# Channel sums moved to GpSimd, expert input products paired and refills halved, and the last expert added by row groups, in a decoder layer with a mixture of experts

**Profile.** One profiled execution on the slowest core, in us unless ns is written; L12 is line 12 of the kernel. 1 busy time (PEld: TensorE's weight loads), 2 busy tenths in 40 slices (PEclk: granted clock), 3 DMA queues, 4 the chain that ended last, 5 costly groups with the idle time before them and its releaser, 6 DMA issues.

```text
span 778.6 us, 10225 instructions
## 1 busy us (share of the span) xinstructions
PE 729.2 (94%) x4207; PEld 439.6 (56%) x4207; DVE 236.0 (30%) x566; ACT 126.3 (16%) x249; POOL 15.2 (2%) x35
## 2 busy tenths in 40 slices
PE   8999999999999999999999999999999689879995
PEld 7859944588888884544445344444443434343452
DVE  3446399561405013561112112211211111111111
ACT  3424001134214010310111101001101000000011
POOL 1112000000000000000000000000000000000000
PEclk9999999999999999999999999999999899989999
DMA  8982244363332682699999999999999999999994
GB/s 304 387 294 78 81 166 154 122 199 120 109 109 109 274 373 109 227 374 409 411 405 407 429 428 428 427 426 428 428 426 428 426 428 426 428 427 429 427 427 167
DMA packets 37807, 246.29 MB, mean 316 GB/s; under 512 B 4435, under 2 KB 6656, under 8 KB 25474
## 3 DMA queue, kind: packets, MB, share of 16 engines
q1 hardware_dynamic: 35362, 245.47, 77.7%
q10 hardware_dynamic: 2400, 0.17, 0.2%
HBM read 244.58 MB, written 1.05 MB: 315 GB/s over the span
## 4 chain that ended last, share of the span: by engine, by line
PE 78%; DMA 18%; ACT 1%; DVE 1%; issue 1%; POOL 0%; SPq 0%; DVEq 0%; POOLq 0%
PE ps L1321 18%; PE ps L1567 14%; PE ps L1333 9%; PE ps L1584 8%; DMA ring<-in_w_exp_out_dram 6%; DMA ring<-in_w_exp_in_dram 6%; DMA arena<-in_w_exp_in_dram 6%; PE ps L1345 5%; PE ps L1545 5%; PE ps L1622 5%; PE ps L1493 4%; PE ps L1599 3%; PE ps L1364 2%; PE ps L1617 2%; PE ps L1279 1%; ACT arena L720 1%
## 5 line engine op out<-in xcount | busy, mean ns | idle before, releaser
L1321 PE MATMUL ps<-xs_hT,ring 128*128 128x256 f32 x640 | 140.8, 380 | 0.2 <-DVE xs_hT L782 0.2
L1321 PEld LDWEIGHTS ps<-xs_hT,ring 128*128 128x128 f32 x640 | 120.8, 190 | 17.5 <-issue 1.6
L1567 PE MATMUL ps<-ring,arena 128*64 128x512 f32 x352 | 81.9, 613 | 1.7 <-DMA ring<-in_w_exp_in_dram 1.7
L1333 PE MATMUL ps<-ring,xs_hT 128*128 128x512 f32 x160 | 69.2, 592 | 0.0
L1567 PEld LDWEIGHTS ps<-ring,arena 128*64 128x64 f32 x352 | 28.3, 135 | 51.8 <-issue 49.3
L1207 DVE TENSOR_TENSOR arena<-arena,ps 128x256 f32<-128x256 f32 x20 | 12.2, 609 | 138.8 <-ACT arena L713 138.8
L1545 PEld LDWEIGHTS ps<-causal,arena 128*128 128x128 f32 x416 | 47.6, 192 | 8.6 <-issue 8.6
L1333 PEld LDWEIGHTS ps<-ring,xs_hT 128*128 128x128 f32 x160 | 30.2, 190 | 36.9 <-issue 36.8
L1567 PE MATMUL ps<-arena 128*64 128x512 f32 x208 | 49.1, 613 | 1.8 <-DVE level_mask L1233 0.9
L1545 PE MATMUL ps<-causal,arena 128*128 128x128 f32 x416 | 50.0, 278 | 0.0
L1622 PE MATMUL ps<-level_mask,chunk_keep 128*128 128x512 f32 x104 | 48.1, 605 | 1.0 <-DVE level_mask L1233 1.0
(11 more groups left out here) (240 smaller groups left out, 609.9 us busy)
## 6 DMA issues: line engine op xcount, KB each, us to landing
ring<-in_w_exp_in_dram SPq DMA_DIRECT2D x35, 2048.0 KB, 35.1
arena<-in_w_exp_in_dram SPq DMA_DIRECT2D x23, 2048.0 KB, 33.8
ring<-in_w_exp_out_dram SPq DMA_DIRECT2D x17, 2048.0 KB, 36.7
ring<-in_w_in_dram SPq DMA_DIRECT2D x14, 2048.0 KB, 10.5
arena<-in_w_exp_out_dram SPq DMA_DIRECT2D x12, 2048.0 KB, 35.0
xs_hT<-in_w_exp_in_dram SPq DMA_DIRECT2D x6, 2048.0 KB, 34.0
ring<-in_w_out_dram SPq DMA_DIRECT2D x2, 2048.0 KB, 7.7
xs_hT<-in_w_exp_out_dram SPq DMA_DIRECT2D x2, 2048.0 KB, 36.8
```

The source lines that it names most:

```text
L1321: last = mm(o[:, c * S2:(c + 1) * S2], w[:, k, c * P:(c + 1) * P], hT[:, k, :], start=k == 0, stop=k == KD - 1)
L1333: last = mm(o[:, a * W:(a + 1) * W], hT[:, k, a * P:(a + 1) * P], w[:, k, :], start=k == 0, stop=k == KD - 1)
L1567: last = mm(ps[f * CAP:(f + 1) * CAP, 6 + n % 2, :].rearrange("p (g q b) -> p g q b", g=2, b=2), xg[:, k, at_slot:at_slot + CAP], high_col ...
```

**Old kernel.**

| what | value |
|---|---|
| median of 3 runs | 781.8 us |
| the profiled execution: time, span | 780.3 us, 778.6 us |
| busy, share of the span | PE 94%, DVE 30%, ACT 16%, POOL 2% |
| HBM read | 244.58 MB |
| moved in 340 to 360, 360 to 380 us | 375, 427 GB/s |
| moved in 380 to 400, 400 to 420, 420 to 440 us | 397, 400, 430 GB/s |
| moved in each window of 40 us from 480 to 760 us | 427 or 428 GB/s |
| PE waiting for the ACT copy at L720 in the experts | 12.0 us in 20 waits |
| a GpSimd (POOL) tensor_tensor of 128x512 at L544 | 1328 ns |
| DVE idle before L920, the first use of the mean | 14.69 us |
| last input products (L1599): 32 small products | 1.93 us |
| one `keep_busy` ahead of them (L1279) | 1.60 us |

**Reference program.**

```python
def conformer_conv(a, b, w_dw, b_dw, ln_g, ln_b):
...
    uf = u.astype(jnp.float32) + b_dw.astype(jnp.float32)
    mu = jnp.mean(uf, axis=-1, keepdims=True)
    var = jnp.mean(jnp.square(uf - mu), axis=-1, keepdims=True)
    uf = (uf - mu) * lax.rsqrt(var + LN_EPS) * ln_g.astype(jnp.float32) + ln_b.astype(jnp.float32)
    return jax.nn.silu(uf).astype(a.dtype)

def hierarchical_moe(h, w_coarse, b_coarse, w_fine, b_fine, w_exp_in, w_exp_out):
...
    y = jnp.zeros(t.shape, jnp.float32)
    for e in range(N_EXPERTS):
        gate, up = jnp.split(t @ w_exp_in[e], 2, axis=-1)
        y = y + combine[:, e:e + 1] * ((jax.nn.silu(gate) * up) @ w_exp_out[e]).astype(jnp.float32)
    return y.astype(h.dtype).reshape(B, S, D)
```

**Change tried.** The change has five parts. (1) GpSimd adds the four channel groups to one, for the mean and for the squares, and TensorE then does one product with the ones in place of four; the variance's product moves behind the first half of the next gate unit. (2) The first two experts of each block do their input products one behind the other, and only then their output products; the order of the loads (`USES`) follows. (3) The turn of the first expert's product is done between the two halves of the second expert's input product, and the second expert's turn ahead of the next gather. (4) The load into the eleventh slot, and the first two refills, are issued in two halves of 1 MB, each as soon as its half of the slot is free. (5) The last expert's result is kept apart, as four row groups of 32 partitions by 256 columns; the rest of its block is scattered between the two halves of its input product, and it is then added alone by eight products of 32 rows and 256 columns.

```diff
+    USES = []
+    for b in BLOCKS:
+        n = len(USES) // EXP
+        USES += [(n, 0), (n, 1), (n + 1, 0), (n + 1, 1), (n, 2)]
+        for i in range(2, len(b)):
+            USES += [(n + i - 1, 2), (n + i, 0), (n + i, 1)]
+        USES.append((n + len(b) - 1, 2))
+    THIRD = {use: i for i, use in enumerate(USES)}
...
+            for third in range(GROUPS * EXP + 1):
+                if EXP <= third < GROUPS * EXP:
+                    sp.wait_ge(s_full, LAST_UNIT[NMIX - NSLOT + third - EXP] + 1)
+                load_use(third, USES[third][0])
...
+            def load_half(third, expert, half, landed_there):
+                k = slice(half * CB // 2, (half + 1) * CB // 2)
+                sp.dma_start(third_rows(third)[:, k, :], third_of(expert, USES[third][1])[:, k, :]).then_inc(landed_there, 16)
+
+
+            sp.wait_ge(s_scat, TT)
+            load_half(SLOTS - 1, USES[SLOTS - 1][0], 0, landed_more[1])
 
             sp.wait_ge(s_few, 1)
             n_most = sp.value_load(few[0:1, 0:1], min_val=0, max_val=SEQ)
             with sp.If(n_most <= CAP):
-                for third in range(GROUPS * EXP + 1, E * EXP):
-                    n, part = third // EXP, third % EXP
-                    if n == FIXED and part == 0:
+                expert = {n: n for n in range(FIXED)}
+                load_half(SLOTS - 1, USES[SLOTS - 1][0], 1, landed_more[1])
+                for third in range(SLOTS, E * EXP):
+                    n = USES[third][0]
+                    if n == FIXED and n not in expert:
                         sp.wait_ge(s_order, 1)
-                    if n >= FIXED and part == 0:
-                        expert = place_in_order(n)
-                    if third < SLOTS:
-                        sp.wait_ge(s_scat, TT)
+                    if n not in expert:
+                        expert[n] = place_in_order(n)
+                    if third < SLOTS + HALVED:
+                        sp.wait_ge(s_half_used, third - SLOTS + 1)
+                        load_half(third, expert[n], 0, landed_half[third - SLOTS])
+                    n_used, part_used = USES[third - SLOTS]
+                    sp.wait_ge(s_in_used[part_used] if part_used < 2 else s_out_used, n_used + 1)
+                    if third < SLOTS + HALVED:
+                        load_half(third, expert[n], 1, third_sem(third)[0])
                     else:
-                        n_used, part_used = (third - SLOTS) // EXP, (third - SLOTS) % EXP
-                        sp.wait_ge(s_in_used[part_used] if part_used < 2 else s_out_used, n_used + 1)
-                    load_third(n if n < FIXED else expert, part, third_rows(third), third_sem(third)[0],
-                               last=third == E * EXP - 1)
+                        load_use(third, expert[n])
...
+            for n, (x, ready) in enumerate(((c_acc, (s_taps, TAPS * CB)), (c_sig, (s_csq, 1)))):
+                pool.wait_ge(*ready)
+                if n:
+                    pool.wait_ge(s_mean_ps, 1)
+                nc.gpsimd.tensor_tensor(c_pair, x[:, 0:2, :], x[:, 2:4, :], ALU.add).then_inc(s_cpair, 1)
+                pool.wait_ge(s_cpair, n + 1)
+                nc.gpsimd.tensor_tensor(c_sum, c_pair[:, 0, :], c_pair[:, 1, :], ALU.add).then_inc(s_csum, 1)
...
+                        if i != 1:
+                            silu(n, width)
                         if i == 0:
                             act.wait_ge(s_GwT_ps, q + 1)
                             nc.scalar.activation(wplaceT, bank(4)[:, 0:S2], ACT.Copy).then_inc(s_GwT, 1)
+                            if q == len(BLOCKS) - 1:
+                                act.wait_ge(s_fourT_ps, 1)
+                                nc.scalar.activation(fourT, bank(5)[:, 0:S2], ACT.Copy).then_inc(s_fourT, 1)
                         if width == CAP:
-                            act.wait_ge(s_T_ps, highs + 1)
                             highs += 1
-                            nc.scalar.activation(e_actT, bank(b)[:, 0:FH].rearrange("p (f t) -> p f t", f=2), ACT.Copy)\
-                                .then_inc(s_T, 1)
-                        act.wait_ge(s_out_used, n + 1)
-                        if width == CAP:
-                            nc.scalar.activation(y_sb[mine, 512:1024], bank(b)[CAP:2 * CAP, :], ACT.Copy).then_inc(s_Ya, 1)
-                        else:
-                            nc.scalar.activation(y_sb[mine, 512:768], ps[2 * LOW:3 * LOW, b, 256:512], ACT.Copy)
-                            nc.scalar.activation(y_sb[mine, 768:1024], ps[3 * LOW:4 * LOW, b, 256:512], ACT.Copy)\
-                                .then_inc(s_Ya, 1)
+                            product_T(n, highs)
+                        if i == 0:
+                            silu(n + 1, members[1][1])
+                        right_columns(n, width, at_slot)
...
+                        v.tensor_copy(y_last[0:CAP, :], bank(b)[0:CAP, 256:512]).then_inc(s_Yv, 1)
...
+            def over_channels(n, done):
+
+                pe.wait_ge(s_csum, n + 1)
+                mm(bank(6)[:, 0:S2], ones[:], c_sum, start=True, stop=True).then_inc(done, 1)
...
             cols_by_tokens(9, 9, (0,))
-            pe.wait_ge(s_taps, TAPS * CB)
-            over_channels(c_acc, s_mean_ps)
+            over_channels(0, s_mean_ps)
             cols_by_tokens(9, 9, (1,))
-            pe.wait_ge(s_csq, 1)
-            over_channels(c_sig, s_var_ps)
...
-            cols_by_tokens(10, 10)
+            cols_by_tokens(10, 10, (0,))
+            over_channels(1, s_var_ps)
+            cols_by_tokens(10, 10, (1,))
...
+                        third = THIRD[n, k // CB]
+                        if k == CB and between is not None:
+                            between()
                         if k % CB == 0:
...
+                        if third < HALVED and k % CB == CB // 2 - 1:
+                            last.then_inc(s_half_used, 1)
...
                 def last_scatter():
 
-                    for c, taken in enumerate((s_Yv, s_Ya)):
-                        pe.wait_ge(taken, E)
-                        for a in range(TT):
-                            scatter_half(a, c).then_inc(s_scat, 1)
+                    pe.wait_ge(s_Yv, E)
+                    pe.wait_ge(s_Ya, E)
+
+
+                    for i in range(2):
+                        if i:
+                            pe.wait_ge(s_first_added, 2 * TT)
+                        for half in range(2):
+                            for a in range(TT):
+                                h = (a + half) % 2
+                                c = 2 * h + (a + i) % 2
+                                rows, cols = slice(c * LOW, (c + 1) * LOW), slice(c * 256, (c + 1) * 256)
+                                mm(result(a)[:, cols], fourT[rows, a * P:(a + 1) * P], y_last[rows, :], start=False,
+                                   stop=False, skip_group_check=True).then_inc(s_all_added[a][h] if i else s_first_added, 1)
...
                 n = highs = 0
                 for q, members in enumerate(BLOCKS):
                     for i, (_, width, at_slot) in enumerate(members):
-                        if n >= 2:
-                            pe.wait_ge(s_Yv, n - 1)
-                            pe.wait_ge(s_Ya, n - 1)
-                        if width == CAP:
-                            high_in(n, q, at_slot)
-                        else:
-                            low_in(n, q, at_slot)
                         if i == 0:
+                            hidden(n, q, width, at_slot)
                             if q:
                                 scatter(n)
                             turn_places(q)
+                            if q == len(BLOCKS) - 1:
+                                turn_last_places()
+                            hidden(n + 1, q, *members[1][1:], lambda: turn_product(n))
+                        elif n == E - 1:
+                            hidden(n, q, width, at_slot, lambda: scatter(n, LAST_AT))
+                        elif i > 1:
+                            hidden(n, q, width, at_slot)
+                        if i and width == CAP:
+                            turn_product(n)
                         if i == len(members) - 1 and q + 1 < len(BLOCKS):
                             pe.wait_ge(s_GwT, q + 1)
                             gather(q + 1)
                         if width == CAP:
-                            high_out(n)
                             highs += 1
+                            high_out(n, highs)
                         else:
                             low_out(n)
```

More of the change, by code:

```diff
@@ L211, in hybrid_decoder_layer @@
         s_mean_ps = sem("conv_mean_in_psum")
+        s_cpair = sem("conv_channel_pairs_added")
+        s_csum = sem("conv_channel_sums_ready")
         s_cdev = sem("conv_deviation_ready")
@@ L278, in hybrid_decoder_layer @@
         s_last = sem("last_upper_rows_landed")
+        s_four = sem("last_places_four_times_ready")
+        s_fourT_ps = sem("last_placesT_in_psum")
```

(112 more changed lines are left out.)

89 lines of the change are left out of this document (50 added, 39 removed).

**Effect.** Run time went down by 0.72%.

The changed kernel takes 776.15 us (median of 4 runs, 775.7 to 776.53) against 782.02 us for the kernel before (4 runs). The ratio is 0.9928 with a 95% interval of 0.9911 to 0.9944: about 5.6 us faster. The forecast was 775.2 us. The profiled executions took 776.53 us (span 774.3) and 780.3 us (span 778.6). The one of before was faster than each of its four timed runs (780.65 to 783.28 us), so the two traces together hold 3.8 us of the difference, and the rest lies between executions: in another 25 runs the kernel before took 778.43 to 783.46 us.

The account below looks back on a forecast made before the run. TensorE was taken to bound the mixer, and weight loads at 427 to 428 GB/s everything from about 340 us. Mixer 2.6, stream 3.3 and tail 0.7 sum to 6.6 us, so 781.8 becomes 775.2 us, range 771.8 to 778.6.

Parts of the forecast that it names:

- Mixer: In the mixer, where TensorE sets the pace: one product per channel sum for four saves 1.3 us twice, 2.6 us.
- GpSimd's additions stay hidden: In the mixer: VectorE idles 14.7 us before the mean, and the variance has several microseconds before its user.
- The end is the full stream plus the tail: From about 340 us: the end is the moment the stream is full, plus its remaining bytes, plus the tail.
- Filling the stream: Behind the router to 420 us: early half load, half refills and pairs close most of the loss; 3.3 us gained.
- Tail: After the last loads: shorter adding, one pair of copies gone, but a late last input product; of about 2.2 us, 0.7 stay.
- a way to a longer time: Whole kernel: three effects together make it end at about 784 us; chance of slower 0.04.
- the losses near 340 us stay: Load stream near 340 us, part of the slower case: the losses are not empty queues and stay; no separate size.
- the variance's later product holds up the convolution: Mixer, part of the slower case: the variance's later product delays the convolution's output; no separate size.
- the delayed last input product costs more than the row groups give: Tail, part of the slower case: the last input product, about 2 us later than its data, outweighs the row groups' gain.

Follow-up runs that it names:

- the unpaired kernel: The changed kernel with experts one behind the other again, loads in that order and no early turns; 780.47 us, ratio 1.0000 to the kernel before.

**Why the prediction was right or wrong.**

The time was nearly right: 775.2 us forecast, 776.15 us measured, with a gain of 5.6 us for 6.6. Not every term was: one missed by 2.0 us, and another effect was not in the forecast at all. **The main cause of the gain is that the experts' input products run in pairs and their turns come early, so that weight slots come free in time for the stream of loads.** (An expert's turn is the turning of its product by TensorE, which a copy on ScalarE and then the output product follow.) Put into the kernel before by themselves they gave 4.0 us (ratio 0.9949, interval 0.9933 to 0.9966), and taken out of the changed kernel they cost 5.6 us (780.47 us, ratio 1.0000); some of that may be the granted clock's, which in that trace was at its lower level from 324.3 to 331.1 us, and in the changed kernel's from 325.3 to 328.7 us. With the pairs kept and only the turns made late the kernel took 779.6 us (ratio 0.9983), so the turns matter as well as the order; how the gain divides between them stays open. The second cause is the channel sums, 2.3 us by themselves (ratio 0.9971).

- **Mixer, forecast 2.6 us: right.** Each sum fell from 1.73 to 0.43 us. VectorE's first step behind the mixer came 2.5 us earlier (321.13 us for 323.67), and the sums alone gave 2.3 us.
- **GpSimd's additions stay hidden: right.** The second sum was ready at 168.66 us and used at 174.32 us, and from there to the last mixer product at 321.11 us the chain of waits holds TensorE's work alone.
- **The end is the full stream plus the tail: right.** The last load packet ended 5.5 us earlier, for 5.9 us forecast (2.6 and 3.3).
- **Filling the stream, 3.3 us from pairs, halves and waits together: the size was right, one of its causes wrong.** The time that the stream of loads lost against its full rate of 427.5 GB/s between 345 and 430 us fell from 3.65 to 0.30 us, and TensorE, which before had been idle there for 4.6 us, 2.9 us of them in five waits for ScalarE's copies, was busy throughout. The pairs and early turns alone brought the loss to 0.13 us. The half loads and half refills, which the forecast counted among the causes, gave nothing in the traces, and the timing leaves up to 2 us open: with whole loads the kernel took 776.38 us (ratio 0.9952, interval 0.9934 to 0.9970), and its last load packet ended at 762.55 us instead of 762.62 us. The windows from 335 to 345 us, which I meant the halves to fill, lost 3.0 us after and 2.5 us before.
- **Tail, forecast a gain of 0.7 us: wrong, it lost 1.3 us** (from the last load packet to the end 11.7 us, before 10.4 us). The step that failed is that the shorter adding would save about 2.2 us, of which 0.7 us would be left after the late last input product. The delay was seen rightly: the scatter of the rest between the last two input products made the output product start 0.6 us after the last load packet, where it had started 0.7 us ahead of it, which is the whole 1.3 us; the three other kernels with this end show the same delay. The gain of 2.2 us on the other side did not exist. The adding took 1.56 us for 3.70 us, but four whole products had given up their first result early: from the end of the last output product to the first copy out of PSUM it took 2.13 us before and 2.17 us after. From then on the stores set the pace: from the first store's issue to the end of the span it was 6.31 us before and 6.33 us after (5.9 to 6.8 us over all eight traces, so the 1.3 us is uncertain by some 0.5 us), although the last store was issued 1.7 us behind the first and not 2.5 us. I had counted the length of the products, where only the time to the first complete result counted.
- **Left out of the forecast: the granted clock.** In the changed kernel it fell to its lower level of 1.2 GHz from 325.3 to 328.7 us, and the products that open the results took 5.38 us instead of 3.68 us. The first gather then started at 331.99 us, against 331.00 us in the trace with the sums alone: 1.0 us of the mixer's gain was gone again.

The forecast named a way to a longer time: the losses near 340 us stay, the variance's later product holds up the convolution, and the delayed last input product costs more than the row groups give. The first and the third came true (3.25 and 3.16 us lost from 325 to 345 us; a tail longer by 1.3 us), the second did not, and the gain between 345 and 430 us outweighed them.

With the old tail put back the changed kernel took 775.59 us, which can't be told from 776.15 us: the timing neither shows nor excludes the 1.3 us. The tail's part rests on the traces alone.

The Trainium skill, in the page "TensorE: Matmul & The Clock Gate", Part 3, gives four products of 32 rows in different row groups a measured speedup of 3.07. This trace agrees that they run together: the first four of them start within 0.02 us and take 0.45 to 0.48 us each. The gain is smaller here, in two groups with a wait between: 16 records took 1.56 us, where 16 of the same 256 columns on all 128 rows would take 3.46 us (an estimate from the channel sums before, 8 such records in 1.73 us). The page "TensorEngine Tiling (Array Packing)" of the Trainium skill says under "PSUM Bottleneck" that "Tiling speeds up TensorE but not PSUM evacuation". The trace agrees: a copy of 128x512 out of PSUM took 0.69 us on VectorE before and after. Behind the copies came the stores, which gained nothing either.

**What to carry to other kernels.**

Where a full stream of loads sets the end, look in the profile for the stretches in which it is not full, and change the order of work there so that slots come free in a row; splitting the first loads let them be issued 2 to 3 us earlier here and brought the last one forward by nothing. Five waits of 0.6 us of an engine that was not the bottleneck on average cost whole microseconds here, as they came in just the 85 us in which TensorE released slots more slowly than the DMA could fill them. In a tail that ends in stores, ask when the first complete piece is ready and not how long the last group of products takes; and work pushed into a gap ahead of the last load needs a gap that is longer than it.

**What the runs showed of the hardware.**

Two things were not expected. First, GpSimd and VectorE held each other up. The timeline of the changed kernel near 166 us:

```profile
165.73 1.27 POOL L603 TENSOR_TENSOR arena<-arena 128x512 f32<-128x512 f32 x1 [17.76 <-ACT arena L684]
165.84 2.24 DVE L1019 TENSOR_TENSOR arena<-arena 128x1024 f32<-128x1024 f32 x1
167.07 1.59 POOL L605 TENSOR_TENSOR arena<-arena 128x256 f32<-128x256 f32 x1
```

The same VectorE product took 1.22 us in the kernel before, with GpSimd idle, and the same GpSimd addition took 0.72 us at 147 us, with no such VectorE product beside it. Here they took 2.24 and 1.59 us: each longer by about what the other's instruction still had to run when it started (1.02 us longer for 1.16 us, and 0.87 for 1.01 us). The page "SBUF — State Buffer" of the Trainium skill, section "SBUF: two separate sides", says of the port pair that the two engines share that whoever starts first holds it for the whole instruction and "the other fully blocks". The trace agrees. It cost nothing, as neither lay on the chain.

Second, the granted clock fell near 325 us in the trace of the changed kernel and in those of all four with one part of it undone, and in none of the other three (before, and the two with one part alone). TensorE did the same work from the last mixer product to the fall in all of them, with a gap of about 0.8 us in its records in each. Two timelines, of the changed kernel and then of the one with the sums alone:

```profile
323.69 1.08 PE L1600 MATMUL ps<-w_router,xs_hT 128*128 128x36 f32 x8 [0.78 <-DVE xs_hT L863]
324.61 5.38 PE L1608 MATMUL ps<-xs_hT,ident 128*128 128x512 f32 x8
```

```profile
323.85 1.08 PE L1513 MATMUL ps<-w_router,xs_hT 128*128 128x36 f32 x8 [0.78 <-DVE xs_hT L795]
324.76 3.68 PE L1521 MATMUL ps<-xs_hT,ident 128*128 128x512 f32 x8
```

The two show the same products with the same gap ahead of them, and 5.38 us against 3.68 us. Whether the fall belongs to these kernels or to the single executions that were profiled stays open: each has one trace. The spread of the times does not tell either: the unpaired kernel's runs lie between 779.46 and 783.44 us, those of the kernel before, whose trace has no such fall, between 778.43 and 783.46 us.
